# A write of zeros placed ahead of a weight load in a cache-compression stage

### What does this kernel compute?

```python
def compress_blocks(rows, cmp_pe, cmp_w1, cmp_w2):
    bsz, T = rows.shape[:2]
    n_sub = T // CMP_STRIDE
    sub = rows[:, :n_sub * CMP_STRIDE].reshape(bsz, n_sub, CMP_STRIDE, 2, N_KV, HEAD_DIM)
    w1 = cmp_w1.reshape(2, CMP_BLOCK // CMP_STRIDE, CMP_STRIDE, HEAD_DIM, CMP_HIDDEN)
    lo = jnp.einsum('bnskgd,ksdh->bnkgh', sub, w1[:, 0])
    hi = jnp.einsum('bnskgd,ksdh->bnkgh', sub, w1[:, 1])
    pe_bias = jnp.einsum('kf,kfh->kh', cmp_pe.reshape(2, CMP_BLOCK * HEAD_DIM), cmp_w1)
    hid = jax.nn.gelu(lo[:, :-1] + hi[:, 1:] + pe_bias[:, None, :])
    return jnp.einsum('bnkgh,khd->bnkgd', hid, cmp_w2)
```

### What does the change do?

The write of the zeros to the spare rows is issued before the load of the second weights. Its own two waits (`spare_zeroed`, and `raw_in[3]`, the first gather landed) stay in front of it, and the wait for `w_used` stays in front of the weight load, which now comes second. Nothing else changes.

```diff
-                sp.wait_ge(w_used, 1)
-                sp.dma_start(w1[:, :, :], w1_rows[:, 1]).then_inc(w_in[1], 16)
                 sp.wait_ge(spare_zeroed, 1)
                 sp.wait_ge(raw_in[3], 16)
                 sp.dma_start(spare_rows.rearrange("(b r) n -> r b n", r=RB), bc(hid[0][0:RB, :, :].rearrange("p a n -> p (a n)").unsqueeze(1), [RB, NMORE, D])).then_inc(spare_out, 16)
+                sp.wait_ge(w_used, 1)
+                sp.dma_start(w1[:, :, :], w1_rows[:, 1]).then_inc(w_in[1], 16)
```

### What did one profiled run look like?

The page is one execution under the profiler, slowest core; times in us unless marked ns, Lnnn a source line. Parts: engine busy times, 40 slices in busy tenths (PEclk is TensorE's granted clock), DMA queues, the critical chain, the costliest instruction groups (busy, mean ns, idle before and its releaser), DMA issues. The chain is left out here.

```text
span 2800.4 us, 32827 instructions
## 1 busy us (share of the span) xinstructions
PE 2261.1 (81%) x12020; PEld 1456.3 (52%) x12020; DVE 1252.6 (45%) x2326; ACT 1067.3 (38%) x2068; POOL 235.7 (8%) x296
## 2 busy tenths in 40 slices
PE   5699998999949879929784897698689997849771
PEld 3577777888847754524221356544356664424220
DVE  4566666666637952221113201477555553421114
ACT  5577877787730331201002101155345553201002
POOL 1011101111000000020001000000122120020001
PEclk9899999999969779959997898779999998969996
DMA  6644544454330650079996702000187773349994
GB/s 229 204 199 197 216 178 160 191 214 187 128 117 30 98 207 18 17 295 400 424 425 251 267 25 77 1 1 1 73 297 254 268 256 136 156 175 425 425 425 163
DMA packets 116818, 546.96 MB, mean 195 GB/s; under 512 B 42609, under 2 KB 50801, under 8 KB 81713
## 3 DMA queue, kind: packets, MB, share of 16 engines
q1 hardware_dynamic: 74896, 299.58, 28.6%
q0 software_dynamic: 26304, 227.56, 21.1%
q10 hardware_dynamic: 15488, 18.07, 1.8%
HBM read 502.24 MB, written 47.00 MB: 196 GB/s over the span
## 5 line engine op out<-in xcount | busy, mean ns | idle before, releaser
L1769 ACT COPY cc_rows<-cc_bank 64x512 f32<-64x512 f32 x512 | 297.8, 582 | 161.4 <-PE cc_bank L1674 131.2
L1737 PE MATMUL cc_bank<-cc_hi,cc_w_hi 128*128 128x512 f32 x768 | 330.5, 430 | 19.3 <-ACT cc_hid L1787 19.3
L1737 PE MATMUL cc_bank<-cc_hi,cc_w_lo 128*128 128x512 f32 x768 | 305.2, 397 | 0.0
L1231 PE MATMUL moe_bank<-all_arena 128*64 128x512 f32 x1024 | 252.8, 650 | 64.0 <-DMA all_arena<-in_moe_w_gate_up 61.1
L1737 PE MATMUL cc_bank<-cc_lo,cc_w_hi 128*128 128x512 f32 x768 | 303.3, 395 | 0.0
L1867 DVE TENSOR_TENSOR cc_lo<-cc_rows,cc_hi 128x1024 fp32r<-128x1024 f32 x128 | 156.8, 1225 | 221.9 <-ACT cc_hi L1778 221.4
L1231 PEld LDWEIGHTS moe_bank<-all_arena 128*64 128x64 f32 x1024 | 82.7, 149 | 231.2 <-issue 152.4
L1674 PE MATMUL cc_bank<-all_ident,cc_raw 128*128 128x128 f32 x1024 | 159.5, 280 | 47.5 <-DMA cc_raw<-in_cache_cmp_kv,cc_idx 27.3
L1674 PEld LDWEIGHTS cc_bank<-all_ident,cc_raw 128*128 128x128 f32 x1024 | 129.2, 144 | 87.7 <-issue 58.2
L1737 PEld LDWEIGHTS cc_bank<-cc_hi,cc_w_hi 128*128 128x128 f32 x768 | 147.0, 191 | 47.1 <-issue 26.2
L1737 PEld LDWEIGHTS cc_bank<-cc_hi,cc_w_lo 128*128 128x128 f32 x768 | 145.9, 190 | 34.4
(11 more groups left out here) (438 smaller groups left out, 3739.0 us busy)
## 6 DMA issues: line engine op xcount, KB each, us to landing
all_arena<-in_moe_w_gate_up SPq DMA_DIRECT2D x64, 2048.0 KB, 36.7
all_arena<-in_moe_w_down SPq DMA_DIRECT2D x64, 1024.0 KB, 39.3
y_rows<-all_arena ACTq DMA_DIRECT2D x32, 512.0 KB, 8.8
all_arena<-in_cache_win_kv SPq DMA_DIRECT2D x8, 1024.0 KB, 5.7
out_s_win<-in_cache_win_kv SPq DMA_DIRECT2D x8, 1008.0 KB
all_arena<-in_kv_w SPq DMA_DIRECT2D x3, 2048.0 KB, 13.6
y_rows<-cc_hid SPq DMA_DIRECT2D x1, 4352.0 KB, 26.7
all_arena<-in_b_w_qg SPq DMA_DIRECT2D x1, 4288.0 KB, 23.6
```

What stands on the lines that cost most here:

```text
L1231: ins = pe.matmul(BG[q][r, :], xgT[q][:, k, r], weights.gate_up[j % RING][e][:, k, :], start=(k == 0), stop=(k == KT - 1))
L1737: ins = pe.matmul(BM[n][:, :], w[:, var, sp_, P * m:P * m + P], x[:, r, var, :, :], start=(sp_ == 0 and i == 0), stop=(sp_ == 7 and i == 2))
L1769: ins = nc.scalar.copy(dst, src)
```

### How fast was the old version?

| quantity | value |
|---|---|
| median of 3 executions | 2809.11 us (2807.53 to 2809.82) |
| profiled execution, its time | 2802.13 us |
| profiled execution, its span | 2800.4 us |
| TensorE (PE) busy | 2261.1 us, 81% |
| VectorE (DVE) busy | 1252.6 us, 45% |
| ScalarE (ACT) busy | 1067.3 us, 38% |
| mean DMA rate | 196 GB/s |

### Faster or slower?

Run time went down by 0.65%.

The kernel with the change takes 2793.44 us (median of 5 runs, 2787.19 to 2796.8), against 2809.11 us before (median of 5 runs taken beside them, 2807.42 to 2816.51). The ratio is 0.9935, with a 95% interval of 0.9916 to 0.9955: 15.7 us less.

What follows compares the result with a forecast made beforehand. TensorE, with the ScalarE copies and VectorE splits feeding it, was taken to set the pace. 15.8 us idle plus 2.7 us clock less 1.5 us gave 17 us, so 2792 us, range 2786 to 2801.

Steps and rivals of the forecast that it cites:

- 34 us were forecast: Synchronization queue, free at 45.65 us: the zeros are issued some 34 us earlier than 79.93 us.
- The landing time: Zeros from hid, behind page-number loads: landing at 80 to 93 us against a need at 89.8 us; 0 to 4 us may stay.
- the 21 us: DMA time estimated for the zeros, counted from about 61 us, when the page-number packets end.
- held back, as forecast: Gather issued at 64.8 and 66.42 us: shares the DMA engines with the zeros, 11 us; a later gather was allowed for.
- Low clock behind the stall: TensorE in the 11 us after the stall, busy 9.98 us at 0.73 of full clock: worth about 2.7 us without the stall.
- The 1.5 us kept back: Subtracted from the gain in the first compression unit for a rest of the wait or a later gather: 1.5 us.
- 15.8: TensorE idle time behind ScalarE's wait for the zeros in the first compression unit, to be gained: 15.8 us.
- The way to the other side: Early zeros delay gathers, TensorE waits as long as for zeros, clock drops in later stages: about 2816 us; slower 0.02.

Runs made afterwards that it cites:

- zeros sent twice: Against the kernel with the change, the zeros are also written to a buffer nobody reads and ScalarE waits for both writes: 2808.55 us, ratio 1.0006.
- order alone: Against the kernel with the change, the zeros still go ahead of the second weights but also wait for `w_used`: 2803.3 us, ratio 0.9989.
- other source: Against the kernel with late zeros ahead of the weights, zeros come from the result buffer in two transfers, without ScalarE's wait: 2792.04 us, ratio 0.9939.
- page numbers behind: Against the kernel with the change, the four page-number loads stand behind the zeros in the same queue: 2790.51 us, ratio 0.9929.

### Why was the prediction right?

The prediction was 2792 us with a range of 2786 to 2801 us, and the kernel takes 2793.4 us. The main cause is a wait that the old order made: ScalarE may not write its product buffer `hid` before the 4352 KB write of zeros that has `hid` as its source has landed. Before the change the write was issued at 79.9 us and ScalarE idled 16.8 us for it; now it is issued at 43.1 us (37 us earlier, where 34 us were forecast), ScalarE doesn't idle there, its copy starts 16.0 us earlier (90.6 instead of 106.6 us), the stage ends 16.5 us earlier, and the whole program takes 15.7 us less. This is the mechanism that was predicted.

- **The wait is the cause, not the traffic.** With the zeros sent as late as before (79.4 us) but from another buffer, so that ScalarE need not wait, the kernel took 2792.0 us against 2806.7 us, nearly the same gain (ratio 0.9939 against 0.9935), with the DMA engines 96% busy between 91 and 107 us. This was shown, not only argued.
- **The earlier issue is what removes the wait.** With the zeros placed ahead of the second weights but still held until the first weights had been used (issue at 79.4 us), ScalarE waited 13.6 us and the kernel took 2803.3 us. The order in the queue alone brings about 3 us. The rest is had only because the zeros no longer stand behind the wait of the weights.
- **The landing time was forecast as 80 to 93 us, with 0 to 4 us of the wait left.** The zeros landed at 89.2 us and nothing was left. That none was left is in part luck: ScalarE came for the buffer at 90.6 us in this profile, at 89.8 us in the one before, and at 88.9 to 90.0 us in those of the four experiments, earlier where the granted clock between 80 and 91 us was higher (0.79) and later where it was lower (0.67). With the zeros sent twice the wait came back as 20.8 us and the time as 2808.6 us. The forecast added up the page numbers until 61 us, 21 us for the zeros and 11 us for the gather. The tiny page-number transfers do hold the zeros back (with those behind the zeros, landing is at 67.0 us), and the total is nearly right, but the 21 us are no fixed cost. Zeros alone move at 202 GB/s with the DMA engines 99% busy, which makes 4.46 MB / 202 GB/s = 22 us; beside the gather, and for the first few us behind the weights, a packet of zeros took half that time.
- **The gather that shares the engines was held back, as forecast, and nobody missed it.** Its landing moved from 78.4 to 89.2 us, and TensorE did not wait for it. The Trainium skill says in "DMA: Bandwidth & Descriptors", section "Queues, rings and completion order", that a DMA engine takes turns between the queues that have work for it. The trace agrees from about 75 us on: between 78 and 80 us the gather moved 44 packets and the zeros 40. It doesn't show it ahead of that: the gather was issued at 66.1 us, and until 74 us only zeros moved (389 packets from 66 to 74 us). What held its first packets back is not known. The two ended together, at 89.2 us.
- **The term that was mis-sized is the clock.** Low clock behind the stall was to give back 2.7 us. From ScalarE's copy to TensorE's first result product it took 11.16 us before (106.61 to 117.77) and 10.46 us after (90.61 to 101.07): 0.7 us. The other runs agree: 11.15 and 11.03 us in the two that had the long wait (order alone, zeros sent twice), 10.46 us in both that had none (other source, page numbers behind). The likely reason is in the windows: in those 11 us ScalarE was busy 9.35 us before and 10.14 us after, and TensorE then waited 1.89 us for ScalarE ahead of its first result product, against 0.66 us before. With TensorE at its full clock, ScalarE's copies and casts set the pace, so most of what the clock gives back is not on the path. No run changed ScalarE's work to test this.
- **The 1.5 us kept back for a rest of the wait or a late gather were not needed.** The two errors nearly cancel, which is luck: 15.8 + 2.7 - 1.5 = 17 us forecast, and 16.0 + 0.7 = 16.7 us in the first unit of the trace, with 15.7 us between the medians.
- **The way to the other side didn't occur.** It held that the early zeros would delay the gathers until TensorE waited for them as long as it had waited for the zeros. In the stage TensorE's transposes wait for a gather once, for the very first one (27.4 us after, 27.3 us before), and the medians show no loss of the gain in later stages.

### What carries over to other kernels?

When a buffer is the source of a large write, the next writer of that buffer waits for the landing, so look at the distance from issue to that writer, and at waits in front of the issue which belong to another transfer. A transfer in an in-order issue program takes over every wait that stands ahead of it. Sum the DMA time of all that shares the engines up to the moment of need, and take the sum as rough, since the time of a packet can depend on what moves beside it. Once the write lands in time, even by 1.4 us, landing sooner brings nothing, and one more transfer of its size brings the wait back in full. A clock regained behind a stall need not come back as time: here 0.7 us of the 2.7 us did, most likely because ScalarE set the pace.

### What did the runs show of the hardware?

- **The same write goes at two rates.** With nothing but zeros moving the engines were 99% busy at 202 GB/s, 0.33 us for a packet of 4 KB; the gather of 66 to 78 us in the kernel before moved its 4.19 MB in some 11 us, about 380 GB/s. But beside the gather a packet of zeros took 0.16 us (78 to 80 us after the change, all traffic together 442 GB/s), and in the kernel before, behind the weights, zeros alone went at 422 GB/s from 88 to 90 us and at 202 GB/s from 92 us on. So neither the direction nor the size of the packets alone sets the low rate. What does was not tried.
- **A gather can stand still behind zeros.** Issued at 66.1 us after the change, it had moved nothing by 74 us; issued at 64.8 us before the change, with the engines free, it moved from about 67 us on.
- **An issue can take long.** The same write took its queue 0.73 us with nothing of its queue still moving (order alone, and page numbers behind), 1.64 us right behind the weights, and 15.04 us behind the four loads of page numbers (8 KB each, in pieces of four bytes), which together held the queue for 37 us after the change and for 48 us when placed behind the zeros. The reason was not tried.
- **The granted clock can dip where nothing differs.** Between 56 and 64 us it was 1.00 before and 0.79 after, behind the same idle time of TensorE (2.10 and 2.11 us). It was 0.79 as well in the kernel that sent the zeros late from another buffer, whose traffic there is that of before, and 1.00 in the one with the page numbers behind. It cost 1.3 us at the next gather (66.1 instead of 64.8 us) and was gone by 79.4 us, where VectorE's position sums end in both.
